# Neighbourhood attention: scores from 64 rows, one pass for bias and maximum, division on GpSimd, transpositions in place of diagonal products

## What was changed

The score product of a head runs over its own 64 rows of `qaT` and `kaT`, the two heads one after the other for each range of keys; `q_pad` is gone. One VectorE instruction adds the bias (and zeros for the context keys), and takes the negated maximum: it writes the negated scores back to PSUM, and ScalarE's exponential has scale -1. The division is a GpSimd multiplication of P by the reciprocal of its sum. P is turned by transpositions, not by products with a diagonal. P and the turned P have four buffers each, and the turned P of the second head is evicted by VectorE. The mask is added for heads 0, 1, 2, 4 and 6 by GpSimd, for 3, 5 and 7 by VectorE.

```diff
@@ tiles
-        diag = [area(21 * K + i * P, (P,)) for i in range(2)]
-        pexp = [area(22 * K + i * 512, (512,)) for i in range(2)]
-        pT = [area(26 * K + i * 512, (4, P)) for i in range(2)]
+        no_bias = area(21 * K, (KSPAN,))
+        pexp = [area(22 * K + i * 512, (512,)) for i in range(4)]
+
+        def bias_and_none(h, ty):
+
+            at = ty * KSPAN
+            if h == 0:
+                v = bc[3][:, at:at + (4 - ty) * KSPAN]
+                return v.rearrange("p (a b) -> p a b", b=KSPAN)[:, 0::3 - ty, :]
+            at += (h - 1) * 3 * KSPAN
+            step = 21 * K - at
+            return arena[:, at:at + 2 * step].rearrange("p (a b) -> p a b", a=2)[:, :, 0:KSPAN]
...
-        q_pad = [hTf[:, 4 * TOK + i * 2 * TOK:4 * TOK + (i + 1) * 2 * TOK].rearrange("p (a b) -> p a b", a=2)
-                 for i in range(2)]
+        pT = [hTf[:, 4 * TOK + i * 512:4 * TOK + (i + 1) * 512].rearrange("p (a b) -> p a b", a=4)
+              for i in range(4)]
@@ GpSimd
-                    pool.tensor_copy(q_pad[hp % 2][0:64, 0, :], qaT[0:64, hp, :]).then_inc(S(l, "qz_more"), 1)
-                    pool.tensor_copy(q_pad[hp % 2][64:128, 1, :], qaT[64:128, hp, :]).then_inc(S(l, "qz_more"), 1)
...
+                for n, (hp, j, e, ranges, _, _) in enumerate(nu):
+                    w = sum(k for _, k in ranges)
+                    pool.wait_ge(S(l, "rinv_ready"), n + 1)
+                    pool.tensor_scalar(pexp[n % 4][:, 0:w], pexp[n % 4][:, 0:w], rinv[:, n:n + 1], None, ALU.mult)\
+                        .then_inc(S(l, "p_normed"), 1)
+                    if j == 1 and e == 1 and hp < NAH // 2 - 1:
+                        mask_bias("bias_in2", 16 * (NAH - 2), 2 * hp + 2)
@@ TensorE
-                        mm = pe.matmul(PS[S_BANKS[n % 4]][:, o:o + kn], q_pad[hp % 2][:, e, j * P:(j + 1) * P],
-                                       kaT[:, hp, k0:k0 + kn], start=True, stop=True)
+                        for e in range(2):
+                            at = slice(64 * e, 64 * e + 64)
+                            mm = pe.matmul(PS[S_BANKS[(2 * m + e) % 4]][:, o:o + kn],
+                                           qaT[at, hp, j * P:(j + 1) * P], kaT[at, hp, k0:k0 + kn],
+                                           start=True, stop=True)
+                            if (k0, kn) == ranges[-1]:
+                                mm.then_inc(S(l, f"s_done{e}"), 1)
...
-                        mm = pe.matmul(PS[3 + n % 2][:, i * P:(i + 1) * P], pexp[n % 2][:, i * P:(i + 1) * P],
-                                       diag[n % 2], start=True, stop=True)
...
+                        pe.wait_ge(S(l, "p_normed"), n + 1)
+                        if m >= 1:
+                            pe.wait_ge(S(l, f"pt_evac{e}"), m)
+                        for i in range(len(nu[n][4])):
+                            mm = pe.transpose(PS[3 + e][:, i * P:(i + 1) * P], pexp[n % 4][:, i * P:(i + 1) * P],
+                                              ident[:, :])
...
+                for m in range(pairs + 3):
+                    if m < pairs:
+                        scores(m)
+                    if 2 <= m < pairs + 2:
+                        turn_p(m - 2)
+                    if m >= 3:
+                        values(m - 3)
@@ ScalarE
+                    act_e.activation(pexp[n % 4][:, 0:w], PS[S_BANKS[n % 4]][:, 0:w], ACT.Exp,
+                                     bias=negmax[:, n % 4:n % 4 + 1], scale=1.0 if ty is None else -1.0,
+                                     accum_out=rsum[:, n:n + 1]).then_inc(S(l, "p_ready"), 1)
...
+                    if m < pairs:
+                        softmax_top(2 * m)
+                    if 2 <= m < pairs + 2:
+                        evac_p(m - 2)
+                    if m < pairs:
+                        softmax_top(2 * m + 1)
@@ VectorE
-                    link(dve.reciprocal(rinv[:, n:n + 1], rsum[:, n:n + 1]))
-                    if n >= 2:
-                        dve.wait_ge(S(l, "pt_done"), n - 1)
-                    dve.tensor_scalar(diag[n % 2], ident[:, :], rinv[:, n:n + 1], None, ALU.mult)\
-                        .then_inc(S(l, "diag_ready"), 1)
+                    dve.reciprocal(rinv[:, n:n + 1], rsum[:, n:n + 1]).then_inc(S(l, "rinv_ready"), 1)
...
-                        link(dve.tensor_tensor(b[:, 0:KSPAN], b[:, 0:KSPAN], bias[h][:, ty, :], ALU.add))
...
+                    if j == 0 and e == 1 and hp:
+
+                        dve.wait_ge(S(l, "bias_in2"), 16 * (NAH - 2))
+                        link(dve.tensor_tensor(bias[h], bias[h], mask, ALU.add))
...
+                        two = b[:, :].rearrange("p (a b) -> p a b", a=2)
+                        dve.tensor_tensor_reduce(two, two, bias_and_none(h, ty), -1.0, BIG, ALU.add, ALU.min, top)\
+                            .then_inc(S(l, "nm_ready"), 1)
...
+                    dve.tensor_copy(pT[n % 4][:, 0:w, :], PS[4][:, 0:w * P].rearrange("p (a b) -> p a b", a=w))\
+                        .then_inc(S(l, "pt_evac1"), 1)
...
+                for m in range(pairs + 2):
+                    if 1 <= m <= pairs:
+                        inverse_sum(2 * m - 2)
+                    if m < pairs:
+                        row_top(2 * m)
+                    if 1 <= m <= pairs:
+                        inverse_sum(2 * m - 1)
+                    if m < pairs:
+                        row_top(2 * m + 1)
+                    if m >= 2:
+                        evac_p(m - 2)
```

More of the change, by code:

```diff
@@ L289, in build @@
         qk_ms_ready qk_rs_ready row_ready trow_done trow_evac
-        vshift tab_in delta_in2 mask_in bias_in0 bias_in1 bias_in2 bias_ready s_done nm_ready
-        qz_first qz_more p_ready diag_ready pt_done pt_evac pv_done o_evac
+        vshift tab_in delta_in2 bias_in0 bias_in1 bias_in2 bias_ready s_done0 s_done1 nm_ready
+        p_ready rinv_ready p_normed pt_done pt_evac0 pt_evac1 pv_done o_evac
         delta_in st_done dec_ready w_mult w_used_r pvr_done hvar_ready hrstd_ready head_normed head_gated ret_norm
@@ L576, in _ @@
                         sp.wait_ge(S(l, "trow_done"), sum(needs_row(u) for u in units))
-                        sp.dma_start(mask, A["na_mask"]).then_inc(S(l, "mask_in"), 16)
+                        sp.dma_start(mask, A["na_mask"]).then_inc(S(l, "bias_in0"), 16)
                         sp.dma_start(bias[0], A["rpb"][l][0]).then_inc(S(l, "bias_in0"), 16)
@@ L710, in _, with mask_bias @@
                                            neghalf[:, 0:NAH], ALU.pow).then_inc(S(l, "qk_rs_ready"), 1)
[L712 to L719, removed]
+                def mask_bias(what, count, h):
+                    pool.wait_ge(S(l, what), count)
+                    pool.tensor_tensor(bias[h], bias[h], mask, ALU.add).then_inc(S(l, "bias_ready"), 1)
+                mask_bias("bias_in0", 32, 0)
                 meet(pool, "pool")
-                mask_bias("bias_in1", (1,))
-                pool.wait_ge(S(l, "bias_ready"), 2)
+                mask_bias("bias_in1", 16, 1)
                 nu = na_units(l)
[L725 to L730, removed]
-                    pool.tensor_copy(q_pad[hp % 2][0:64, 0, :], qaT[0:64, hp, :]).then_inc(S(l, "qz_more"), 1)
-                    pool.tensor_copy(q_pad[hp % 2][64:128, 1, :], qaT[64:128, hp, :]).then_inc(S(l, "qz_more"), 1)
[L733 to L737, removed]
+                for n, (hp, j, e, ranges, _, _) in enumerate(nu):
[5 more added lines that the diff above has]
+                        mask_bias("bias_in2", 16 * (NAH - 2), 2 * hp + 2)
                 meet(pool, "pool")
@@ L912, in _, with scores @@
                 pe.wait_ge(S(l, "vshift"), 32)
[L914 to L921, removed]
+                pairs = len(nu) // 2
+                def scores(m):
+                    hp, j, _, ranges, _, _ = nu[2 * m]
+                    if m >= 2:
+                        pe.wait_ge(S(l, "p_ready"), 2 * m - 2)
@@ L922, in scores @@
                     o = 0
                     for k0, kn in ranges:
-                        mm = pe.matmul(PS[S_BANKS[n % 4]][:, o:o + kn], q_pad[hp % 2][:, e, j * P:(j + 1) * P],
-                                       kaT[:, hp, k0:k0 + kn], start=True, stop=True)
-                        o += kn
[L927 to L932, removed]
-                    if n >= 2:
-                        pe.wait_ge(S(l, "pt_evac"), n - 1)
-                    for i in range(len(tiles_)):
-                        mm = pe.matmul(PS[3 + n % 2][:, i * P:(i + 1) * P], pexp[n % 2][:, i * P:(i + 1) * P],
-                                       diag[n % 2], start=True, stop=True)
-                    mm.then_inc(S(l, "pt_done"), 1)
@@ L940, in values @@
-                def values(n):
+                        for e in range(2):
[5 more added lines that the diff above has]
+                                mm.then_inc(S(l, f"s_done{e}"), 1)
@@ new lines, in scores, with turn_p @@
+                        o += kn
+                def turn_p(m):
```

(77 more changed lines are left out.)

## What the kernel has to compute

```python
scale = d ** -0.5                                   # d = 64, 8 heads
s_lat = einsum('bjqhd,bkjnhd->bhjqkn', qr, kr) * scale   # 256 latent keys
s_lat = where(mask, s_lat + bias, NEG_INF)
s_ctx = einsum('bjqhd,bmhd->bhjqm', qr, k_ctx) * scale   # 256 context keys
p = softmax(concatenate([s_lat, s_ctx], -1))
o = p_lat @ v + p_ctx @ v_ctx
# layer 0 only, 256 context tokens:
p = softmax(einsum('bqhd,bkhd->bhqk', q, k) * scale); o = p @ v
```

## Where the time went without the edit

| what | value |
|---|---|
| time, median of 3 | 2651.91 us (2647.62 to 2652.49) |
| span of the profiled execution | 2644.8 us |
| TensorE busy | 2319.1 us (88%) |
| VectorE busy | 1729.6 us (65%) |
| ScalarE busy | 1367.6 us (52%) |
| GpSimd busy | 458.5 us (17%) |
| attention stage, layer 0 (first to last of its TensorE work) | about 394 to 500 us |
| attention stage, layer 1 | about 1715 to 1794 us |

### One profiled run, no edit

How to read it: one execution, slowest core, us unless ns; L and a number is a source line. 1 busy time by engine, 2 the same in 40 slices (tenths; PEclk the granted TensorE clock), 3 DMA queues, 4 the chain that set the end, 5 groups by cost and what they waited for, 6 DMA issues and landing times.

```text
span 2644.8 us, 37328 instructions
## 1 busy us (share of the span) xinstructions
PE 2319.1 (88%) x13304; PEld 1883.2 (71%) x13304; DVE 1729.6 (65%) x2382; ACT 1367.6 (52%) x1811; POOL 458.5 (17%) x416
## 2 busy tenths in 40 slices
PE   3999989999589999999963999899959999999994
PEld 2888988774467777777753889887547777777773
DVE  2423226583578888888868423266558888888886
ACT  2221215541167777777753222255127777777773
POOL 2200002040022211221215200021111221122120
PEclk7999999999689999999996999999969999999997
DMA  7355220211589999999943452302269999999993
GB/s 271 138 201 195 73 72 39 82 36 52 191 283 342 340 336 335 333 339 340 333 157 126 175 203 72 102 33 82 80 232 320 326 330 338 330 328 330 334 323 117
DMA packets 228814, 573.52 MB, mean 217 GB/s; under 512 B 23409, under 2 KB 24433, under 8 KB 222065
## 3 DMA queue, kind: packets, MB, share of 16 engines
q1 hardware_dynamic: 209136, 551.18, 59.5%
q0 software_dynamic: 19584, 21.03, 2.3%
HBM read 576.32 MB, written 44.56 MB: 235 GB/s over the span
## 4 chain that ended last, share of the span: by engine, by line
PE 72%; DVE 16%; issue 3%; DMA 3%; ACT 2%; POOL 1%; POOLq 1%; SPq 0%; DVEq 0%; ACTq 0%
PE PS L1075 33%; PE PS L894 19%; DVE w_lo L1791 5%; PE PS L985 3%; PE PS L1004 3%; DVE x_lo L1791 3%; PE PS L924 2%; PE PS L936 2%; DVE arena L1817 2%; PE PS L1101 2%; PE PS L972 2%; PE PS L830 2%; ACT a_hi L1328 1%; PE PS L950 1%; DMA arena<-in_norm_ffn_w 1%
## 5 line engine op out<-in xcount | busy, mean ns | idle before, releaser
L1791 DVE TENSOR_TENSOR w_lo<-arena,w_hi 128x1024 fp32r<-128x1024 f32 x768 | 916.4, 1220 | 79.8 <-ACT w_hi L1313 68.8
L1313 ACT ACTIVATE w_hi<-arena 128x1024 fp32r<-128x1024 f32 x768 | 807.0, 1060 | 205.8 <-PE PS L1075 205.0
L894 PE MATMUL PS<-wc_hi,h_hi 128*128 128x256 f32 x1408 | 411.9, 293 | 26.1 <-DVE h_lo L1522 21.1
L894 PE MATMUL PS<-wc_hi,h_lo 128*128 128x256 f32 x1408 | 403.3, 286 | 0.0
L894 PE MATMUL PS<-wc_lo,h_hi 128*128 128x256 f32 x1408 | 403.3, 286 | 0.0
L1075 PE MATMUL PS<-w_hi,x_hi 128*128 128x512 f32 x1024 | 317.5, 391 | 4.3 <-ACT w_hi L1313 4.3
L894 PEld LDWEIGHTS PS<-wc_hi,h_hi 128*128 128x128 f32 x1408 | 275.1, 195 | 61.1 <-issue 61.1
L1075 PE MATMUL PS<-w_lo,x_hi 128*128 128x512 f32 x1024 | 317.0, 391 | 0.0
L1075 PE MATMUL PS<-w_hi,x_lo 128*128 128x512 f32 x1024 | 316.8, 391 | 0.0
L894 PEld LDWEIGHTS PS<-wc_hi,h_lo 128*128 128x128 f32 x1408 | 275.5, 196 | 0.0
L894 PEld LDWEIGHTS PS<-wc_lo,h_hi 128*128 128x128 f32 x1408 | 275.1, 195 | 0.0
(11 more groups left out here) (171 smaller groups left out, 3058.7 us busy)
## 6 DMA issues: line engine op xcount, KB each, us to landing
arena<-in_exp_w_gate SPq DMA_DIRECT2D x64, 2048.0 KB, 10.0
arena<-in_exp_w_up SPq DMA_DIRECT2D x64, 2048.0 KB, 10.8
arena<-in_exp_w_down SPq DMA_DIRECT2D x64, 2048.0 KB, 8.0
arena<-in_w_in SPq DMA_DIRECT2D x64, 512.0 KB, 3.3
arena<-in_ada_w SPq DMA_DIRECT2D x20, 1024.0 KB, 5.0
bc<-in_ada_w SPq DMA_DIRECT2D x20, 1024.0 KB, 4.9
arena<-y_d SPq DMA_DIRECT2D x20, 512.0 KB, 8.6
arena<-in_ada_w SPq DMA_DIRECT2D x4, 2048.0 KB, 14.4
```

The source lines that it names most:

```text
L894: mm = pe.matmul(bank[:, tile * HC:(tile + 1) * HC], x[:, kk, t * P:(t + 1) * P], y[w % 3][:, k, :], start=(kk == 0 and i == 0 and tile == 0),
L1313: act_e.activation(w_hi[u % 3][:, :, :], raw(s, u), ACT.Copy).then_inc(S(l, "whi_ready"), 1)
L1791: dve.tensor_tensor(dst, src, hi.bitcast(F32), ALU.subtract).then_inc(S(l, ready), 1)
```

## Forecast, written ahead of the run

TensorE bounded the attention stages before; afterwards hand-overs among four nearly equal engines would give 3.3 us a latent pair. Saving 48 us on latent and 6 on context pairs, less 6 given back, nets 48: 2604 us, range 2588 to 2630.

## On the chip

Faster: a run takes 1.8% less time than it did.

The changed kernel takes 2601.82 us (median of 4, 2599.81 to 2607.0) against 2650.34 us for the kernel before on the same chip: a ratio of 0.9819, 95% interval 0.9808 to 0.9831, or 48.5 us less. The profiled execution spans 2597.9 us, 46.9 less than before.

A forecast was written before the change was run, and what follows sets the result against it.

The forecast's parts named there:

- TensorE sets the pace before: In both attention stages TensorE was taken as the pacing engine, busy in all but 0.15 of 20 us.
- Transpositions halve the turning: Turning P in the attention stages: one record a block instead of two, from 1.9 to about 1.0 us a latent pair.
- Row halves overlap, so scores halve: Score products of two heads on separate row halves overlap, so scores fall from 1.8 to 0.9 us a latent pair.
- TensorE's remainder of 2.9 us a pair: TensorE work left for a latent pair after turning and scores shrink: 2.9 us.
- GpSimd's scaling at most 1.28 us: Each scaling of P on GpSimd costs at most its two-input product of that size, 1.28 us; two make 2.5.
- A period of 3.3 us, put down to hand-overs of four nearly equal engines: Attention stages after the change: a latent pair takes 3.3 us, 1.5 less, with hand-overs between four nearly equal engines.
- 48 us from latent pairs, 6 from context pairs, 6 given back: Savings of 1.5 us for 32 latent and about 0.8 for 8 context pairs; VectorE mask additions and longer first round cost 6.
- 2.5 us a pair: GpSimd's two scalings for a latent pair, each at most 1.28 us, with a mask addition now and then.

## Looking back

### Why the prediction was right in time, and where its steps were off

The forecast was 2604 us (2588 to 2630), the measured time 2601.8, against 2650.3 before. The main cause is the smaller TensorE work of the attention stages. With that work put back in full (score products over 128 rows, turning by a product with the identity) and the rest of the change kept, the kernel took 2634.5 us; with the score products back on separate 64-row halves 2615.1; with transpositions as well, which is the changed kernel, 2601.8. Taken in this order, TensorE work accounts for 32.7 of the 48.5 us, and all else in the change for the first 15.3 to 15.8.

A pair below is the same tile of 128 queries for two heads; a latent pair has 512 keys, a context pair 256. TensorE computes its scores, turns P, and multiplies P by V.

- **TensorE sets the pace before.** Right as to the engine, and incomplete. With all else of the change in place, the same number of TensorE records took 99.2 and 78.4 us in the two stages instead of 107.0 and 84.4. Of these 13.8 us, 6.8 are idle time of TensorE: before, it waited at some units for VectorE's chain of bias, maximum, reciprocal and diagonal (0.15 to 0.32 us each time once the stage was under way), and at the start and end of the stage. The other 7.0 are busy time: by units of one head a latent pair took 4.88 us even where nothing was waited for, by pairs 4.72. The forecast gave this part of the change nothing.
- **Transpositions halve the turning.** Right: one record a block instead of two, 1.02 us a latent pair instead of 1.98. In the final arrangement this brought 13.2 us.
- **Row halves overlap, so scores halve.** Right: 1.06 us a pair instead of 1.92. With the products of both heads put on the same 64 rows they took 1.92 us again and that kernel 42.7 us more, some of it perhaps by a lower clock. The Trainium skill says in "TensorE: Matmul & The Clock Gate", section "Why this matters for your kernels", that one product over 32 rows takes as long as one over 128 and that the gain lies in running several on different rows at once. The trace agrees for 64 rows: 1.92 us for eight records over the same 64 rows, and 1.92 over 128.
- **TensorE's remainder of 2.9 us a pair.** Measured 1.06 + 1.02 + 1.02 = 3.1. The missing part lies in the scores, put at 0.9 as half of 1.8. The 1.8 was itself low: the line it was read from shows no next start, and by starts two groups of four records took 0.97 and 0.91. And not all of it halves: over 128 rows eight records took 1.92 us and four 1.06, over 64-row halves 1.06 and 0.63, so about 0.2 us a group stays. Sixteen turning records took 1.78 us behind 128-row scores and 1.98 behind 64-row ones. The Trainium skill, "TensorEngine Tiling (Array Packing)", section "Key Properties", says that a change of tiling mode drains the engine; the 0.2 us agrees with it, though no run separates it.
- **GpSimd's scaling at most 1.28 us.** This term was mis-sized. It took 1.56 us for 512 columns, 3.13 a pair, just above TensorE's 3.1, and the mask additions of 1.8 us stand in the same queue. The bound was taken from a product of two tensors (1.28 us, the one instruction of that size), assumed to be dearer than one tensor by a number in each row; here it was cheaper. The Trainium skill, "GPSIMD Engine Reference", section "Engine selection", has one-input work on GpSimd at roughly line rate. The trace differs: 1.56 us against 0.69 for VectorE's copy of 512 columns out of PSUM, the nearest row, and the measurement decides.
- **A period of 3.3 us, put down to hand-overs of four nearly equal engines.** The size was near, the reason not. In the second layer GpSimd ran 54.7 us without a gap for 16 pairs, 3.42 a pair: 3.13 for two scalings and the rest mask additions. VectorE and ScalarE were busy 13.49 and 12.70 of 20 us there. With GpSimd's multiplication cut to 16 columns the kernel took 2579.6 us, 22.3 less, with TensorE in an unbroken row. Only in the first layer did the chain also pass over TensorE and VectorE, and GpSimd was busy 18.46 of 20 us.
- **48 us from latent pairs, 6 from context pairs, 6 given back.** The stages gained 23.7 us in the first layer and 22.1 in the second. The second has 16 latent pairs and no other, so it gave back 1.9 of the 24 forecast. The first has eight context pairs more and gained only 1.6 us more, where 6 were forecast.

That the total came within 3 us is in part luck. For GpSimd the forecast had 2.5 us a pair, and 0.8 more for hand-overs that no row supported; the 3.3 stood close to the 3.42 of an engine that handed over without a gap. Put in a row, the runs give 15.3 us for all but TensorE's work, 55.0 for TensorE's work when the scaling is short (2634.5 to 2579.6), and 22.3 that the full scaling takes back. These are differences of the same times, so that they add up to 48.0 is no proof of its own. Which edit saved the idle time (the single VectorE pass, the diagonal's end or four buffers) was not separated, and why TensorE's busy time for the same records is shorter by pairs stays open.

### What to carry to other kernels

An engine that is busy 99% of a window can still do the same work in less time: compare the period of one unit of work in two arrangements. A detour of the chain of waits is not all lost time either: here one of 1.63 us left TensorE idle for 0.32. Read the loss from the idle time of the engine that sets the pace. When work is moved to an idle engine, take its price from that very operation on that engine at that width, then add up the engine's whole queue for one period. Here 0.3 us more a unit than assumed made it the new limit. And before an experiment is read as "taken back", see in its trace that the group's time did go back.

### What the runs showed of the hardware that was not expected

- FP32 products over 64 rows overlapped between the row halves whether the heads alternated or not: eight records took 1.06 us with the heads in turn and 1.07 with all of one head first.
- GpSimd's multiplication by a number in each row cost 1.56 us at 512 columns, 1.04 at 256 and 0.37 at 16, more than its product of two tensors at 512 (1.28).
- With both heads on the same rows the granted clock stayed at its lower level, a share of 0.50, for the first 16 us of the first attention stage and the first 18 of the second, though TensorE was busy 5.00 of 5 us in the windows from the sixth microsecond on. With the heads on different halves it was 1.00 after 5 us of the first stage and 10 of the second, with TensorE busy 4.86 and 5.00 of 5 in the windows that follow. Why is open.
